# Gate products of an inverse level put in one piece behind the level

### What does this kernel compute?

```python
def step(S, inp):
    r_t, d_t, k_t, v_t, kk_t, b_t = inp
    sa = -jnp.einsum('bhij,bhj->bhi', S, kk_t)
    S = S * d_t[:, :, None, :] + sa[..., None] * b_t[:, :, None, :] + v_t[..., None] * k_t[:, :, None, :]
    return S, jnp.einsum('bhij,bhj->bhi', S, r_t)
```

```python
proj = h @ lw['w_in']
...
gates = jax.nn.sigmoid(proj[..., OFF_GATE:]).reshape(bsz, L, N_BRANCH, D_MODEL)
...
merged = jnp.sum(up * gates, axis=2)
```

### Which lines change?

In each of the five levels the call that places gate work between the first product and the wait for its copy is dropped, and the call at the level's end places three shares where it placed two. The total per level is the same; nothing else differs.

```diff
                     for t, c in pairs_tc:
                         mm = homes[t](ps[:, 6 + t, cols64(c)], NLB[:, at(t, c), :], U[:, at(t, c), :])
                     mm.then_inc(sem("x1"), 1)
-                    filler(1)
                     pe.wait_ge(sem("chain_c"), 9 * i + l + 5)
                     for t, c in pairs_tc:
                         mm = homes[t](ps[:, 6 + t, cols64(2 + c)], TT[:, at(t, c), :], X1[:, at(t, c), :])
...
                             mm = blocks(ps[:, 3, cols64(at(t, c))], X1[:, at(t, c), :], TT[:, at(t, c), :])
                         mm.then_inc(sem("inv_mm"), 1)
-                    filler(2)
+                    filler(3)
```

### Where does the old version spend its time?

The page is one execution under the profiler, slowest core; times in us unless marked ns, Lnnn a source line. Parts: engine busy times, 40 slices in busy tenths (PEclk is TensorE's granted clock), DMA queues, the critical chain, the costliest instruction groups (busy, mean ns, idle before and its releaser), DMA issues.

```text
span 1560.6 us, 25137 instructions
## 1 busy us (share of the span) xinstructions
PE 1456.7 (93%) x10341; PEld 872.8 (56%) x10341; DVE 670.2 (43%) x1312; ACT 300.8 (19%) x521; POOL 184.2 (12%) x268
## 2 busy tenths in 40 slices
PE   8999999999999999999999999999998398888975
PEld 5788666566666666666666656665444132222322
DVE  5746269942343333534324214778644310101116
ACT  3000231131212121221221352000212011111113
POOL 3006500001211110100000100000000001101100
PEclk9999999999999999999999999999999599989998
DMA  7011011131422322221131211755002869766648
GB/s 221 28 54 55 5 42 29 39 119 57 122 69 59 125 52 83 52 82 51 43 132 56 92 55 57 313 203 207 29 35 91 300 254 347 262 223 221 218 178 331
DMA packets 47234, 194.58 MB, mean 125 GB/s; under 512 B 6408, under 2 KB 6904, under 8 KB 42512
## 3 DMA queue, kind: packets, MB, share of 16 engines
q1 hardware_dynamic: 28144, 116.13, 21.4%
q0 software_dynamic: 18976, 76.85, 13.7%
HBM read 352.90 MB, written 41.38 MB: 253 GB/s over the span
## 4 chain that ended last, share of the span: by engine, by line
PE 85%; DMA 5%; DVE 3%; issue 2%; SPq 2%; ACT 1%; POOL 0%; POOLq 0%; DVEq 0%; ACTq 0%
PE ps L566 33%; PE ps L634 8%; PE ps L943 7%; PE ps L745 7%; PE ps L992 6%; PE ps L1092 6%; PE ps L1106 4%; PE ps L887 3%; DMA arena<-in_w_gu 3%; SPq L493 1%; PE ps L581 1%; DMA scr<-h_rows,idx 1%; PE ps L587 1%; PE ps L601 1%; PE ps L1071 1%
## 5 line engine op out<-in xcount | busy, mean ns | idle before, releaser
L566 PE MATMUL ps<-arena,wring 128*128 128x344 f32 x1728 | 543.2, 461 | 0.6 <-DVE arena L1501 0.6
L566 PEld LDWEIGHTS ps<-arena,wring 128*128 128x128 f32 x1728 | 313.0, 189 | 152.9 <-issue 1.9
L1092 PE MATMUL ps<-arena,scr 128*32 128x512 f32 x1280 | 150.6, 618 | 17.1 <-DMA arena<-in_w_gu 16.9
L2148 POOL DMA_DIRECT2D gate_scratch<-stage x96 | 52.3, 546 | 571.2 <-ACT stage L1232 495.5
L943 PE MATMUL ps<-arena,wring 128*128 128x344 f32 x384 | 111.2, 451 | 0.0
L1092 PEld LDWEIGHTS ps<-arena,scr 128*32 128x32 f32 x1280 | 39.5, 113 | 112.7 <-issue 83.4
L745 PEld LDWEIGHTS ps<-scr 64*64 64x64 f32 x1792 | 67.6, 134 | 53.9 <-issue 53.1
L943 PEld LDWEIGHTS ps<-arena,wring 128*128 128x128 f32 x384 | 72.5, 189 | 38.6
L1106 PE MATMUL ps<-arena,scr 128*32 128x512 f32 x640 | 76.8, 622 | 14.1 <-issue 12.7
L1232 ACT ACTIVATE stage<-ps 128x344 f32<-128x344 f32 x84 | 38.4, 457 | 263.8 <-PE ps L566 263.7
L745 PE MATMUL ps<-scr 64*64 64x64 f32 x1792 | 86.4, 224 | 0.3 <-ACT scr L1263 0.3
(11 more groups left out here) (432 smaller groups left out, 1705.7 us busy)
## 6 DMA issues: line engine op xcount, KB each, us to landing
arena<-in_w_gu SPq DMA_DIRECT2D x336, 512.0 KB
arena<-in_w_dn SPq DMA_DIRECT2D x80, 1024.0 KB
wring<-in_w_all SPq DMA_DIRECT2D x55, 512.0 KB, 3.7
gate_scratch<-stage POOLq DMA_DIRECT2D x96, 172.0 KB, 2.2
arena<-gate_scratch POOLq DMA_DIRECT2D x4, 2064.0 KB, 8.4
scr<-gate_scratch POOLq DMA_DIRECT2D x4, 2064.0 KB, 10.0
arena<-y_rows SPq DMA_DIRECT2D x16, 512.0 KB, 9.9
arena<-in_w_out SPq DMA_DIRECT2D x2, 2048.0 KB, 16.1
```

The costliest lines, as they stand in the source:

```text
L566: mm = pe.matmul(ps[:, c, 0:CW], wring[:, slot, k, :], H[:, k, chunk(c)], start=k == 0, stop=k == KT - 1)
L1092: mm = pe.matmul(ps[S * j:S * (j + 1), i % 2, :], XT[i % 2][:, k * P + S * j:k * P + S * (j + 1)], GU[j][:, k * 2 * HID:(k + 1) * 2 * HID] ...
L2148: pool.dma_start(gate_scratch[:, g:g + 1, chunk(c)], stage[:, c:c + 1, :]).then_inc(sem(f"gate_out{c}"), 16)
```

### How fast was the old version?

| what | value |
|---|---|
| median of three runs | 1564.29 us |
| the profiled execution, its own time / its span | 1562.7 / 1560.6 us |
| TensorE matmul busy, whole span | 1456.7 us, 93% |
| share of TensorE in the chain that ended last | 85% |
| gate and projection products (line 566), share of that chain | 33% |
| TensorE busy in 604 to 672 us, within the loop | 67.11 of 68 us, clock 1.00 |
| VectorE busy in the same stretch | 25.47 us |
| ScalarE busy in the same stretch | 14.38 us |
| copies of `X1` (line 1263), whole span | 40, mean 384 ns |

### What happened to the run time?

New time over old: 1.0099, so slower.

The kernel after took 1582.17 us, the median of four runs (1578.66 to 1582.82), beside 1564.9 us for the kernel before, whose median was by then that of four runs. The ratio is 1.0099 with a 95% interval of 1.007 to 1.0128: between 11 and 20 us slower.

What follows compares the result with a forecast made beforehand. TensorE was taken to set the loop's pace, busy for 67.11 of 68 us. New idle time of 0.58 us less 0.21 us for a saved switch gives 0.37 us a level, 15 us in all: 1579 us, between 1570 and 1587.

Steps and rivals of the forecast that it cites:

- The first term: Between a level's first and second product: with no gate work there, TensorE has 0.58 us of new idle time a level.
- The second term: Gate work in each level: one switch into it fewer of two, saving 0.21 us a level.
- The third statement: At the level's end: VectorE gives nothing back, as two shares already hide the next level's mask until 653.56.
- The sum: Per level in the loop: 0.58 - 0.21 = 0.37 us slower, 15 us for 8 iterations of 5 levels.
- The stages behind the loop: After the loop: they start later by the loop's added time and have no wait that would take it up.
- The clock: Whole kernel: the clock should stay, since the gaps are short beside the work.
- The strongest way to the other side: Between the products: draining matmul queue hides the idle time; only the switch counts, 40 times 0.21 us, 1556 us; faster given 0.05.

### Why was the prediction right?

The forecast was a kernel slower by 15 us, 1579 us, with a range of 1570 to 1587. Measured were 1582.17 us, 17.3 us by the medians and 11 to 20 us by the interval. The loop in which the change acts became longer by 15.5 us (555.6 to 571.1 us).

The main cause is the copy of a level's first product from PSUM to SBUF by ScalarE, which TensorE has to wait for before the second product. Before, a share of gate work lay in that place and hid it; TensorE waited for one of the 40 copies, for 0.3 us. In the kernel after nothing lies there, and TensorE waits for all 40, 21.2 us in all. With the last matmuls running out, the time without new work is 0.58 us a level, 23.2 us for 40 levels; 8 us of it come back because two pieces of gate work a level became one, 0.20 us each, and 15.2 us are left. Two runs show that it is this wait: with a second copy put ahead of each one in the kernel after, the waits rose to 32.3 us and the loop by 11.3 us, and with the same second copy in the kernel before, where gate work covers it, the loop stayed at 555.5 us. A third run shows that the larger piece behind the level is not what costs: with that piece left at its old size and the share put ahead of the first level instead, the loop still took 570.2 us.

- The first term was the time that TensorE has no work between the products, forecast as 0.58 us a level from the end of the copy, the 0.06 us from there to the second product in the one level where the copy had been late, and the start of the gate work that would fall away. It measured 0.58 us: the second product starts 0.97 us after the first, and had started 1.75 us after it with 1.36 us of gate work between. The trace calls 0.50 us of it a wait. In the other 0.08 us the last matmuls still run out by their modelled ends, and in the kernel before the next gate work had already started in that time.
- The second term was what is saved by one piece of gate work instead of two, forecast as 0.21 us from a line through a piece of four and one of eight records. It measured 0.20 us: the piece of twelve records takes 3.67 us, the two had taken 3.87.
- The third statement was that VectorE gives nothing back. In a level of the kernel after, the mask for the next level ends at 659.41 us and TensorE takes up its product at 662.20: the added share behind the level covers what was covered already.
- The sum, 0.37 us a level, measured 0.38 us (5.48 against 5.10), 15.2 us for 40 levels. The remaining 0.3 us of the loop's 15.5 are within the rounding of the marks, since 0.01 us a level is 0.4 us in all, and one copy that came late by 1 us, told of below, is of that order too.
- The stages behind the loop were said to take up nothing. They took 673.3 us against 672.5.
- The clock was forecast to stay. The granted clock was 0.974 over the profiled execution before and 0.976 after, and 1.00 in 604 to 672 us of both.
- The strongest way to the other side, that the wait is hidden because the queue of matmuls is still running out, so that only the saved switch counts, fell: the waits stand in the trace, 0.50 us in nearly every level.

The whole change thus costs what the two terms leave. Had the loss been judged by the copy's own 0.38 us against the 0.20 us saved, it would have come out at half its size. What counts is the time in which the engine has nothing to start, from the moment at which the next piece could have followed to the moment at which the waiting product does.

### What carries over to other kernels?

When an engine that sets the pace goes through a chain with other engines, give each link of the chain that it waits on its own piece of independent work, at least as long as that link; more work behind a link that is covered already hides nothing. Then count the pieces, since each switch costs too: here a piece between the products costs 0.20 us and hides 0.58 us, and it pays, while a further piece that hid nothing, between the second product and the inverse product, cost 0.34 us a level. To find out whether a latency is exposed, double it in both orders: 0.28 us more copy cost 0.28 us a level in the one and nothing in the other.

### What did the runs show of the hardware that was not expected?

A further piece of 128x128 gate work between 64x64 products costs on both sides. In the run that put a further piece of gate work into the level, the gate work took 0.20 us more and the small products around it 0.16 us more. Whether the change between the two sizes costs this, or any new group of products would, no run tells. Only the first part could be read from the kernel before; in the change itself the second part is not saved, since second and inverse product take 0.84 us after a wait (657.69 to 658.53) as they did after gate work (650.21 to 651.05).

One copy of the 40 came late in five of the six traces, in the first level of the fifth iteration. In the kernel after it starts 1.31 us after the last pair of records of its product (650.46 to 651.77), where 0.29 us is usual (662.44 to 662.73 two levels on), and TensorE waits 1.5 us for it instead of 0.5. In the kernel before, the same copy is the only one that ended a wait. In the run where five shares more of gate work lay ahead of the first level and ScalarE had been idle for 6.91 us before the copy, it came in time, and the longest wait was 0.5 us. In the five traces in which it was late it started 1.75 to 2.33 us after the end of ScalarE's instruction before it. What holds it up was not tried.
